# Mixer parameters behind the second feed-forward step, squares and root table behind the evictions, and a router that takes its input block by block

## The chip, the cores and the metric

The kernel runs on one core of a Trainium2 chip. The metric is device time in microseconds for the whole program. Three runs of the kernel before took 1678.73, 1680.14 and 1680.47 us; the median is 1680.14 us.

## The reference

One sequence of 256 positions and width 1024 passes through two blocks, all in fp32. What matters here:

```
x = x + mixer(rms_norm(x, norm1))                      # attention and a gated recurrence
h = rms_norm(x, norm2)
aff = softmax(h @ w_router)                            # 16 experts
gate, idx = top_k(aff.T, 32)                           # each expert takes 32 positions
x = x + scatter(gate * (silu(h[idx] @ w_gate) * (h[idx] @ w_up)) @ w_down)
for l in 0, 1:                                         # second block
    h = x + 0.5 * swiglu(rms_norm(x, ffn1_norm[l]), ...)          # width 2816
    lam = exp(sum(lq1 * lk1)) - exp(sum(lq2 * lk2)) + lam_init    # differential attention
    softplus(-lru_lambda)                                         # recurrence's decay
    h = h + mixer2(rms_norm(h, mix_norm[l]), lam, softplus, ...) @ w_out
    x = h + 0.5 * swiglu(rms_norm(h, ffn2_norm[l]), ...)
out = rms_norm(x, final_norm)
```

## The kernel before

Each engine has its own program, written out by hand in the order in which it runs; semaphores tie them together. x stands in SBUF as two tiles of 128 positions; PSUM has eight banks of 2 KB per partition. Banks 4 to 7 hold the sum that becomes the next x (tile 0 in 4 and 5, tile 1 in 6 and 7), banks 0 to 3 the products of the moment.

Where a part ends and the next begins, the order is always the same (`update_raw`, `norm`, `roots` on ScalarE, `keep_right`, `norm`, `inverses` on VectorE, `turn_raw` on PE). ScalarE copies tile 0 and the left half of tile 1 from PSUM to x (L1052, `keep`), VectorE the right half (L1476). PE transposes x in 16 pieces of 128x128 (L535). The evictions of these transposes multiply by the norm's weight (L1034 on ScalarE, L1457 or L1459 on VectorE); for the second block they also split each value into a high and a low part. The root mean square itself is not needed for that: it is a factor per position and is applied behind the products. For it, ScalarE squares tile 0 and the left half of tile 1 with a running sum (L1043, `squares`), VectorE the right half (L1432); VectorE adds two sums (L1439), ScalarE takes the roots (L1047), VectorE inverts them (L1469). ScalarE and VectorE then write the inverses into two diagonal matrices (`first_diag`, `second_diag`), with which PE spreads them along the columns (L885).

ScalarE holds the table of one set of functions at a time. Loads are put in by the compiler ahead of the first function that needs another set. `sqrt_table()` (L1097) is a small Sqrt on one column whose only use is that such a load comes there and not later. It is run 11 times. Before the change, the squares of tile 0 stand in `update_raw`, between the copy of tile 0 and that of tile 1's left half; the squares of tile 1 are in `roots`.

The router (L772) multiplies each of the 16 transposed pieces (8 blocks of the width by 2 tiles of positions) by 16 columns of `w_router`: tile 0's eight blocks, then tile 1's; the trace shows them as 32 matmul instructions, two to each call. ScalarE evicts blocks 0 to 3, VectorE blocks 4 to 7; the semaphore `xT_done` counts both. The logits are written to bank 0, where the transposed blocks 0 and 1 lay. Then VectorE takes maxima (L1715, L1716), ScalarE the Exp (L1238), and a chain of VectorE and PE picks the positions and gathers the first expert's rows.

The expert loop runs 16 times. SyncE loads each expert's three matrices in six halves of 2 MB (L443) into eight places; a place is loaded again when PE has used it. Eight halves are issued before the first expert starts. ScalarE's loop entry is the one with Exp's table; its body has copies (L1243, L1246, L1251) and one Silu (L1249).

The layer loop runs twice over: a first feed-forward part, the mixer, a second feed-forward part. A feed-forward part has 11 steps of 256 columns. For each of the gate, up and down pieces ScalarE writes a high part (L1259, `hi`), VectorE the low part (L1787, `lo`), and PE takes three products of the parts (L573 to L575 for gate and up, L598 to L600 for down). In a step, ScalarE does: high part of the next gate piece, high part of the next up piece, Silu (L1275), high part of the down piece, high part of the hidden values (L1279). VectorE does: low parts of gate and up, scaling of gate and up by the inverse root (L1806, L1809), their product (L1813), low part of down, low part of the hidden values (L1817). ScalarE's program has steps 0 and 1 written out, then a loop of 4 passes with two steps each, then the last step. VectorE's has a loop of 5 passes and the last step.

Between the second diagonal matrix and the first step of the first feed-forward part stands the work on the mixer's parameters: on VectorE L1838 to L1858 (products of the lambda vectors, a series for the logarithm in softplus), with two Exps of ScalarE between (L1304, L1306). Their results are read in the mixer behind that part.

## Time and profile before

| what | value |
|---|---|
| median of three runs | 1680.14 us |
| profiled execution | 1679.07 us, its span 1677.3 us |
| PE busy | 1588.4 us, 95% of the span |
| PE weight loads | 1320.2 us, 79%, beside the matmuls |
| VectorE busy | 812.5 us, 48% |
| ScalarE busy | 680.6 us, 41% |
| chain that ended last | PE 80%, VectorE 7%, DMA 6%, ScalarE 3% |
| mean granted clock of PE | 0.935 |

The profile is of one execution. Times of its timeline count from the span's start. A row of a timeline gives start and length of an instruction (or of several of one kind, with "x" and their count), the engine, the line of the kernel, the operation, and in brackets how long its engine was idle before it and which instruction of which engine released it. Lengths of neighbours on one engine overlap a little, since an instruction starts before the one ahead of it has left the pipeline. A granted clock of 1.00 is 2.4 GHz, 0.50 is 1.2 GHz. The part with experts ends at about 690 us; layer 0 follows to about 1181 us, layer 1 to about 1670 us.

### The profile page before, as it was taken

To read this page: it belongs to the slowest core of one execution; us is meant where nothing else is said; L and a number is where in the kernel's file an instruction comes from. 1 tells how busy PE (TensorE), PEld (TensorE's weight loads), DVE (VectorE), ACT (ScalarE), POOL (GpSimd) and SP (SyncE) were. 2 spreads that over 40 slices of the span, in tenths; PEclk is the share of its full clock that TensorE was granted. 3 is DMA by queue.
4 is the path that set the end of the run, shared out by engine and by line. 5 is a ranking of instruction groups with operands and counts; after the bars stand their busy time and mean duration, and the time that the engine had idled before them with its cause. 6 is when DMAs were issued, how large, how long until landed. Compare 5 with 4: busy or idle time off the path is not lost.

```text
span 1677.3 us, 26700 instructions
## 1 busy us (share of the span) xinstructions
PE 1588.4 (95%) x10902; PEld 1320.2 (79%) x10902; DVE 812.5 (48%) x1093; ACT 680.6 (41%) x749; POOL 48.0 (3%) x38
## 2 busy tenths in 40 slices
PE   7996879999999988899999999999999999999998
PEld 7895755555555544799999989999899989899997
DVE  4679631111111111555556766555655556766554
ACT  5563231212121212544345655343643454753343
POOL 0006200000000000000000000000000000000000
PEclk9898967878787879899999999999999999999999
DMA  7632479999999999665555336554555546346552
GB/s 235 178 101 76 171 322 429 426 429 428 429 428 428 429 428 428 237 205 196 177 175 176 126 126 221 180 185 166 179 195 179 186 139 202 125 149 203 181 194 75
DMA packets 164073, 400.19 MB, mean 239 GB/s; under 512 B 5752, under 2 KB 136232, under 8 KB 151592
## 3 DMA queue, kind: packets, MB, share of 16 engines
q1 hardware_dynamic: 162824, 397.74, 63.7%
q10 hardware_dynamic: 1184, 1.57, 0.3%
q8 instruction: 42, 0.69, 0.2%
q14 instruction: 23, 0.19, 0.0%
HBM read 398.23 MB, written 1.06 MB: 238 GB/s over the span
## 4 chain that ended last, share of the span: by engine, by line
PE 80%; DVE 7%; DMA 6%; ACT 3%; issue 3%; POOL 0%; SPq 0%; ACTq 0%; DVEq 0%; POOLq 0%
PE ps L573 12%; PE ps L574 12%; PE ps L575 12%; PE ps L804 10%; PE ps L598 6%; PE ps L599 6%; PE ps L600 6%; PE ps L792 5%; PE ps L812 4%; DMA ring<-w_expert_up 4%; PE ps L853 3%; DMA ring<-w_in 2%; ACT w1h_sb L1117 1%; DVE ring L1557 1%; DVE w1l_sb L1505 1%
## 5 line engine op out<-in xcount | busy, mean ns | idle before, releaser
L1787 DVE TENSOR_TENSOR wl_sb<-raw_sb,wh_sb 128x2048 fp32r<-128x2048 f32 x162 | 371.0, 2292 | 322.8 <-ACT wh_sb L1259 322.5
L573 PE MATMUL ps<-xTh_sb,wh_sb 128*128 128x256 f32 x1696 | 482.4, 284 | 9.1 <-DVE xTl_sb L1459 5.7
L574 PE MATMUL ps<-xTl_sb,wh_sb 128*128 128x256 f32 x1696 | 479.9, 283 | 0.0
L575 PE MATMUL ps<-xTh_sb,wl_sb 128*128 128x256 f32 x1696 | 479.8, 283 | 0.0
L1259 ACT ACTIVATE wh_sb<-raw_sb 128x2048 fp32r<-128x2048 f32 x162 | 310.3, 1916 | 322.3 <-PE ps L575 319.2
L573 PEld LDWEIGHTS ps<-xTh_sb,wh_sb 128*128 128x128 f32 x1696 | 325.2, 192 | 12.5 <-DVE xTl_sb L1459 7.0
L574 PEld LDWEIGHTS ps<-xTl_sb,wh_sb 128*128 128x128 f32 x1696 | 325.3, 192 | 1.5
L575 PEld LDWEIGHTS ps<-xTh_sb,wl_sb 128*128 128x128 f32 x1696 | 325.3, 192 | 0.0
L804 PE MATMUL ps<-ring,work 128*32 128x512 f32 x1152 | 155.6, 692 | 7.3 <-DMA ring<-w_expert_up 7.2
L598 PE MATMUL ps<-wh_sb,hidh_sb 128*128 128x512 f32 x384 | 151.2, 394 | 1.2 <-DVE wl_sb L1787 1.2
L599 PE MATMUL ps<-wl_sb,hidh_sb 128*128 128x512 f32 x384 | 149.9, 390 | 0.0
L600 PE MATMUL ps<-wh_sb,hidl_sb 128*128 128x512 f32 x384 | 149.5, 389 | 0.0
L804 PEld LDWEIGHTS ps<-ring,work 128*32 128x32 f32 x1152 | 38.5, 125 | 104.7 <-issue 92.9
L1765 DVE COPY work<-ps 128x512 f32<-128x512 f32 x32 | 31.1, 1048 | 166.9 <-PE ps L804 166.9
L812 PEld LDWEIGHTS ps<-const_sb,work 128*128 128x128 f32 x512 | 85.7, 261 | 13.4 <-issue 13.4
L1251 ACT ACTIVATE work<-ps 128x512 f32<-128x512 f32 x16 | 9.6, 597 | 200.1 <-PE ps L804 200.1
L812 PE MATMUL ps<-const_sb,work 128*128 128x32 f32 x512 | 88.6, 338 | 0.0
L792 PE MATMUL ps<-work,xn_sb 128*128 128x32 f32 x544 | 87.1, 329 | 1.0 <-DVE work L1738 1.0
L792 PEld LDWEIGHTS ps<-work,xn_sb 128*128 128x128 f32 x544 | 85.3, 250 | 1.1 <-issue 1.1
L598 PEld LDWEIGHTS ps<-wh_sb,hidh_sb 128*128 128x128 f32 x384 | 72.2, 188 | 16.3 <-DVE wl_sb L1787 2.0
L600 PEld LDWEIGHTS ps<-wh_sb,hidl_sb 128*128 128x128 f32 x384 | 72.1, 188 | 15.4
L599 PEld LDWEIGHTS ps<-wl_sb,hidh_sb 128*128 128x128 f32 x384 | 72.3, 188 | 13.8 <-issue 0.5
(303 smaller groups left out, 1826.9 us busy)
## 6 DMA issues: line engine op xcount, KB each, us to landing
ring<-w_expert_gate SPq DMA_DIRECT2D x24, 2048.0 KB, 20.7
ring<-w_expert_up SPq DMA_DIRECT2D x24, 2048.0 KB, 22.2
ring<-w_expert_down SPq DMA_DIRECT2D x24, 2048.0 KB, 27.7
raw_sb<-ffn_gate SPq DMA_DIRECT2D x44, 1024.0 KB, 5.2
raw_sb<-ffn_up SPq DMA_DIRECT2D x44, 1024.0 KB, 5.2
raw_sb<-ffn_down SPq DMA_DIRECT2D x44, 1024.0 KB, 4.7
raw_sb<-w_in SPq DMA_DIRECT2D x22, 1024.0 KB, 5.2
ring<-w_in SPq DMA_DIRECT2D x16, 1024.0 KB, 5.8
```

Of the source, the lines that this page charges most:

```text
L573: pe.matmul(to, w_h[:, k, fs], x_h[:, k, :], start=k == 0, stop=False)
L574: pe.matmul(to, w_h[:, k, fs], x_l[:, k, :], start=False, stop=False)
L575: mm = pe.matmul(to, w_l[:, k, fs], x_h[:, k, :], start=False, stop=k == KD - 1)
L598: pe.matmul(to, left_h[:, k, ts], w_h[:, k, ns], start=False, stop=False, skip_group_check=True)
L599: pe.matmul(to, left_h[:, k, ts], w_l[:, k, ns], start=False, stop=False, skip_group_check=True)
L600: mm = pe.matmul(to, left_l[:, k, ts], w_h[:, k, ns], start=False, stop=last and k == 1, skip_group_check=True)
L792: mm = pe.matmul(bank(UP_PS)[:, k * CAP:k * CAP + CAP], xn[:, t, k * P:k * P + P], hot_next[:, t, :], start=t == 0, stop=t == TT - 1)
L804: mm = pe.matmul(bank(b + n)[j * CAP:j * CAP + CAP, :], stationary[:, Q4 * h + j, :], w[:, j, 512 * n:512 * n + 512], start=h == 0, stop=h ...
L812: mm = pe.matmul(bank(b)[:, i * CAP:i * CAP + CAP], src[:, k, :], fold, start=True, stop=True)
L853: mm = pe.matmul(bank(4 + 2 * t + n), back[:, t * P:t * P + P], y4[n], start=False, stop=False, skip_group_check=True)
L1259: nc.scalar.activation(wh[j], raw[j], ACT.Copy).then_inc(sem["w_hi"], 1)
L1787: dve.tensor_tensor(wl[j], raw[j], wh[j].bitcast(F32), ALU.subtract).then_inc(raw_free[j], 1)
```

## The change

1. The router's matmuls run over the blocks in the order 0, 4, 1, 5, 2, 6, 3, 7, both tiles for each block, and wait for each block by itself. The semaphore `xT_done` becomes two, `xT_act` and `xT_dve`, which count single blocks. A first wait for two blocks of ScalarE keeps bank 0 from being written before its transposed blocks are evicted. To stay within the number of semaphores, `gate_sg` and `gate_lf` become one, `gate_log`.
2. The squares of tile 0 move from `update_raw` to the head of `roots`. This holds in all five places: the experts' start and both feed-forward parts of both layers.
3. `sqrt_table()` is taken out before `update_raw` at these five places. The other calls stay.
4. The work on the mixer's parameters becomes a function on both engines, run behind step 1 of the first feed-forward part. VectorE's steps 0 and 1 are now written out before its loop, as on ScalarE.

```
-            pe.wait_ge(sem["xT_done"], 2)
-            for t in range(TT):
-                for k in range(KD):
+            pe.wait_ge(sem["xT_act"], 2)
+            for i in range(KD):
+                k = i // 2 + (KD // 2) * (i % 2)
+                pe.wait_ge(*((sem["xT_dve"], i // 2 + 1) if i % 2 else (sem["xT_act"], i // 2 + 1)))
+                for t in range(TT):
                     mm = pe.matmul(bank(0)[:, t * NE:t * NE + NE], xT[:, k, t * P:t * P + P], router[:, k, :],
-                                   start=k == 0, stop=k == KD - 1)
+                                   start=i == 0 and t == 0, stop=i == KD - 1, skip_group_check=True)
...
                 act.wait_ge(sem["half_done"], half)
                 keep(0, ALL, bank(4, 2))
-                squares(0, ALL, bank(4, 2))
                 act.wait_ge(*done)
                 keep(1, LEFT, bank(6))
 
             def roots(n):
 
+                squares(0, ALL, bank(4, 2))
                 squares(1, LEFT, bank(6))
                 first_root(n)
                 second_root(n)
...
             hi_mixed(2, 4)
-            sqrt_table()
             update_raw(1, 1, (sem["acc_done"], 1))
...
-            def ffn(L, f, free):
+            def ffn(L, f, free, between=lambda: None):
...
                 step(0, 0, first=True)
                 step(1, 1)
+                between()
                 with act.Fori(1, STEPS // 2) as i:
...
             with act.Fori(0, DEPTH2) as L:
-                sqrt_table()
                 hi(buf(0, GATE), nth(L, 0, GATE, 0), (used[0], 1 + PRODUCTS[0] * L))
...
-                act.wait_ge(sem["lru_u"], L + 1)
-                nc.scalar.activation(lc_u, lc_ab, ACT.Exp, scale=-1.0).then_inc(sem["lru_c"], 1)
-                act.wait_ge(sem["d_lamx"], L + 1)
-                nc.scalar.activation(lamv[:, 2:4], lamv[:, 0:2], ACT.Exp).then_inc(sem["d_lame"], 1)
-                ffn(L, 0, (sem["stage_done"], NE + L))
+                def parameters():
+
+                    act.wait_ge(sem["lru_u"], L + 1)
+                    nc.scalar.activation(lc_u, lc_ab, ACT.Exp, scale=-1.0).then_inc(sem["lru_c"], 1)
+                    act.wait_ge(sem["d_lamx"], L + 1)
+                    nc.scalar.activation(lamv[:, 2:4], lamv[:, 0:2], ACT.Exp).then_inc(sem["d_lame"], 1)
+
+                ffn(L, 0, (sem["stage_done"], NE + L), parameters)
...
-                    with dve.Fori(0, STEPS // 2) as i:
+                    step(0, 0)
+                    step(1, 1)
+                    between()
+                    with dve.Fori(1, STEPS // 2) as i:
                         step(0, 2 * i)
                         step(1, 2 * i + 1)
```

On VectorE, `parameters()` holds L1838 to L1858 unchanged, and `ffn(0)` becomes `ffn(0, parameters)`.

## Rows read from the trace of the kernel before

**Rows 1.** The page's slices (40 of 41.9 us): DMA busy, in tenths.
```profile
DMA  7632479999999999665555336554555546346552
```

**Rows 2.** Windows: engines' busy us (instructions), then granted clock, DMA share, GB/s.
```profile
core 0: us, PE busy (x) PEld busy (x) DVE busy (x) ACT busy (x) POOL busy (x), PEclk, DMA share, GB/s
214.80:220.84 6.04, 6.04 (x33) 6.00 (x34) 2.28 (x6) 3.90 (x5) 0.00 (x0) 0.59 1.01 434
240.00:245.00 5.00, 5.00 (x36) 1.28 (x32) 0.00 (x0) 0.91 (x2) 0.00 (x0) 0.68 0.25 52
```

**Rows 3.** SyncE's timeline: start, length, queue, line, transfer, count.
```profile
243.23 2.21 SPq L443 DMA_DIRECT2D ring<-w_expert_up  x2
```

**Rows 4.** PE's and VectorE's timelines at the router; idle time before in brackets.
```profile
214.80 6.04 PE L772 MATMUL ps<-one_sb,xT_sb 128*128 128x16 f32 x32 [1.53 <-DVE xT_sb L1457]
...
213.08 1.66 DVE L1457 TENSOR_SCALAR xT_sb<-ps,one_sb 128x256 f32<-128x256 f32 x4 [0.87 <-PE ps L535]
```

**Rows 5.** ScalarE's timeline at the router.
```profile
212.65 1.57 ACT L1034 ACTIVATE xT_sb<-ps,one_sb 128x256 f32<-128x256 f32 x4 [0.53 <-PE ps L535]
...
215.66 0.29 ACT L1047 ACTIVATE stat<-stat 128x1 f32<-128x1 f32 x1 [0.69 <-DVE stat L1439]
...
217.92 1.28 ACT L1235 ACT_TABLE_LOAD   x1
...
221.30 0.36 ACT L1238 ACTIVATE work<-ps,work,stat 128x16 f32<-128x16 f32 x1 [1.89 <-DVE work L1716]
```

**Rows 6.** ScalarE's timeline where layer 0 begins.
```profile
686.43 1.28 ACT L1097 ACT_TABLE_LOAD   x1 [0.80 <-PE ps L804]
...
687.73 0.20 ACT L1097 ACTIVATE stat<-const_sb 128x1 f32<-128x1 f32 x1
...
690.54 1.01 ACT L1043 ACTIVATE xn_sb<-ps 128x1024 f32<-128x1024 f32 x1
...
691.54 0.60 ACT L1052 ACTIVATE x_sb<-ps 128x512 f32<-128x512 f32 x1
...
697.34 0.65 ACT L1043 ACTIVATE xn_sb<-ps 128x512 f32<-128x512 f32 x1
```

**Rows 7.** Groups by line, ScalarE's table loads: count, busy, mean ns, idle before.
```profile
L1243 ACT ACT_TABLE_LOAD x16 | 20.5, 1283 | 0.3
...
L1097 ACT ACT_TABLE_LOAD x8 | 10.3, 1283 | 4.1 <-issue 2.3 <-DVE stat L1471 1.0 <-PE ps L804 0.8
...
L1275 ACT ACT_TABLE_LOAD x4 | 5.1, 1283 | 0.1
```

**Rows 8.** PE's timeline, layer 0's first feed-forward part, and in its loop.
```profile
686.73 3.67 PE L853 MATMUL ps<-work 128*128 128x512 f32 x8 [0.92 <-DVE work L1777]
...
694.47 0.39 PE L573 MATMUL ps<-xTh_sb,wh_sb 128*128 128x256 f32 x1 [1.10 <-DVE xTl_sb L1459]
...
706.28 0.61 PE L885 MATMUL ps<-diag_sb,xT_sb 128*128 128x128 f32 x4
...
742.66 0.28 PE L573 MATMUL ps<-xTh_sb,wh_sb 128*128 128x256 f32 x1
```

**Rows 9.** VectorE's timeline, layer 0.
```profile
701.40 0.17 DVE L1838 TENSOR_SCALAR work<-work 128x2 f32<-128x2 f32 x1
...
706.25 4.49 DVE L1787 TENSOR_TENSOR wl_sb<-raw_sb,wh_sb 128x2048 fp32r<-128x2048 f32 x2
```

**Rows 10.** PE's list of waits: for whom, us in total, times, longest.
```profile
PE ps L573 <- DVE wl_sb L1787: 3.4, 2, 1.7
```

**Rows 11.** ScalarE's timeline where layer 1 begins.
```profile
1181.40 0.60 ACT L1052 ACTIVATE x_sb<-ps 128x512 f32<-128x512 f32 x1 [0.70 <-PE ps L600]
```

**Rows 12.** The loop of that part: ScalarE's timeline, then VectorE's.
```profile
731.64 1.91 ACT L1259 ACTIVATE wh_sb<-raw_sb 128x2048 fp32r<-128x2048 f32 x1 [3.32 <-PE ps L575]
...
742.28 0.64 ACT L1275 ACTIVATE work<-work 128x512 f32<-128x512 f32 x1 [2.96 <-DVE work L1806]
...
733.58 2.29 DVE L1787 TENSOR_TENSOR wl_sb<-raw_sb,wh_sb 128x2048 fp32r<-128x2048 f32 x1 [2.86 <-ACT wh_sb L1259]
```

More of the change, by code:

```diff
@@ L1035, in norm @@
                                              scale=weight[:, k:k + 1])
-                    if part is not None and k % 2:
+                    if part is None:
+                        a.then_inc(sem["xT_act"], 1)
+                    elif k % 2:
                         a.then_inc(sem["xT_hi"], 1)
-                if part is None:
-                    a.then_inc(sem["xT_done"], 1)
             def squares(t, ns, of):
@@ L1136, in logs @@
                 act.wait_ge(sem["lb_ready"], 2)
-                act.wait_ge(sem["gate_sg"], 2)
+                act.wait_ge(sem["gate_log"], 2)
                 for d in range(2):
@@ L1456, in norm @@
                     if part is None:
-                        v = dve.tensor_scalar(xT[:, k, :], turned, weight[:, k:k + 1], None, ALU.mult)
+                        dve.tensor_scalar(xT[:, k, :], turned, weight[:, k:k + 1], None, ALU.mult).then_inc(sem["xT_dve"], 1)
                     else:
@@ L1462, in norm @@
                             v.then_inc(sem["xT_lo"], 1)
-                if part is None:
-                    v.then_inc(sem["xT_done"], 1)
             def inverse(n, t):
@@ L1535, in sums @@
                 lf = lev_e[0].rearrange("p (d h n) -> p d h n", d=2, h=HH)
-                dve.wait_ge(sem["gate_lf"], d + 1)
+                dve.wait_ge(sem["gate_log"], 2 + d + 1)
                 for h in range(HH):
@@ L1787, in lo, with ffn @@
                     dve.tensor_tensor(wl[j], raw[j], wh[j].bitcast(F32), ALU.subtract).then_inc(raw_free[j], 1)
-                def ffn(f):
+                def ffn(f, between=lambda: None):
                     q, n = STEPS * (2 * L + f), (3 * STEPS + MIX) * f + 2
@@ L1836, in _ @@
                 second_diag(3 * L + 2)
-                ch.link(dve.tensor_scalar(lc_y, pf("lam"), -1.0, None, ALU.mult))
-                dve.tensor_tensor(lc_ab, lc_y, pf("lam"), ALU.max).then_inc(sem["lru_u"], 1)
-                for i, (a, b) in enumerate((("lq1", "lk1"), ("lq2", "lk2"))):
-                    v = dve.tensor_tensor_reduce(lam_j, pf(a), pf(b), 1.0, 0.0, ALU.mult, ALU.add, lamv[:, i:i + 1])
-                    ch.link(v) if i == 0 else v.then_inc(sem["d_lamx"], 1)
-                dve.wait_ge(sem["lru_c"], L + 1)
@@ L1844, in _ @@
-                ch.link(dve.tensor_scalar(lc_den, lc_u, 2.0, None, ALU.add))
-                ch.link(dve.reciprocal(lc_den, lc_den))
-                ch.link(dve.tensor_tensor(lc_z, lc_u, lc_den, ALU.mult))
-                ch.link(dve.tensor_tensor(lc_z2, lc_z, lc_z, ALU.mult))
-                ch.link(dve.tensor_scalar(lc_p, lc_z2, 1.0 / (2 * LOG1P_TERMS - 1), None, ALU.mult))
-                for i in range(LOG1P_TERMS - 2, -1, -1):
-                    ch.link(dve.scalar_tensor_tensor(lc_p, lc_p, 1.0 / (2 * i + 1), lc_z2 if i else lc_z, ALU.add, ALU.mult))
@@ L1851, in _ @@
-                ch.link(dve.tensor_scalar(lc_y, lc_y, 0.0, None, ALU.max))
-                ch.link(dve.scalar_tensor_tensor(lc_p, lc_p, 2.0, lc_y, ALU.mult, ALU.add))
-                dve.tensor_scalar(lc_c, lc_p, -LRU_C, None, ALU.mult)
-                dve.tensor_scalar(lc_n, lc_p, LRU_C, None, ALU.mult).then_inc(sem["lru_b"], 1)
-                dve.wait_ge(sem["d_lame"], L + 1)
-                ch.link(dve.tensor_tensor(lamv[:, 4:5], lamv[:, 3:4], lamv[:, 2:3], ALU.subtract))
-                ch.step(dve.tensor_tensor(lamv[:, 5:6], lamv[:, 4:5], pf("lam0"), ALU.subtract))
@@ L1858, in _, with parameters @@
-                ch.step(dve.tensor_tensor(lamv[:, 6:7], pf("subg"), pf("oml"), ALU.mult))
+                def parameters():
+                    ch.link(dve.tensor_scalar(lc_y, pf("lam"), -1.0, None, ALU.mult))
+                    dve.tensor_tensor(lc_ab, lc_y, pf("lam"), ALU.max).then_inc(sem["lru_u"], 1)
+                    for i, (a, b) in enumerate((("lq1", "lk1"), ("lq2", "lk2"))):
+                        v = dve.tensor_tensor_reduce(lam_j, pf(a), pf(b), 1.0, 0.0, ALU.mult, ALU.add, lamv[:, i:i + 1])
+                        ch.link(v) if i == 0 else v.then_inc(sem["d_lamx"], 1)
+                    dve.wait_ge(sem["lru_c"], L + 1)
+                    ch.link(dve.tensor_scalar(lc_den, lc_u, 2.0, None, ALU.add))
+                    ch.link(dve.reciprocal(lc_den, lc_den))
+                    ch.link(dve.tensor_tensor(lc_z, lc_u, lc_den, ALU.mult))
+                    ch.link(dve.tensor_tensor(lc_z2, lc_z, lc_z, ALU.mult))
+                    ch.link(dve.tensor_scalar(lc_p, lc_z2, 1.0 / (2 * LOG1P_TERMS - 1), None, ALU.mult))
+                    for i in range(LOG1P_TERMS - 2, -1, -1):
+                        ch.link(dve.scalar_tensor_tensor(lc_p, lc_p, 1.0 / (2 * i + 1), lc_z2 if i else lc_z, ALU.add, ALU.mult))
+                    ch.link(dve.tensor_scalar(lc_y, lc_y, 0.0, None, ALU.max))
+                    ch.link(dve.scalar_tensor_tensor(lc_p, lc_p, 2.0, lc_y, ALU.mult, ALU.add))
+                    dve.tensor_scalar(lc_c, lc_p, -LRU_C, None, ALU.mult)
+                    dve.tensor_scalar(lc_n, lc_p, LRU_C, None, ALU.mult).then_inc(sem["lru_b"], 1)
+                    dve.wait_ge(sem["d_lame"], L + 1)
+                    ch.link(dve.tensor_tensor(lamv[:, 4:5], lamv[:, 3:4], lamv[:, 2:3], ALU.subtract))
+                    ch.step(dve.tensor_tensor(lamv[:, 5:6], lamv[:, 4:5], pf("lam0"), ALU.subtract))
+                    ch.step(dve.tensor_tensor(lamv[:, 6:7], pf("subg"), pf("oml"), ALU.mult))
@@ L1859, in _ @@
                 neg_lam, sub_gain = lamv[:, 5:6], lamv[:, 6:7]
-                ffn(0)
+                ffn(0, parameters)
                 lo_mix(0)
```

9 lines of the change are left out of this document (4 added, 5 removed).

## The prediction, made before the changed kernel was run

> **What bounds the kernel now.** I read the forty slices of the page first [rows 1]. From the seventh slice to the sixteenth the DMA engines are nine tenths busy or more: these are the experts, whose weights arrive at the DMA's full rate. Then I read who bounds the rest: the list of waits and PE's timeline, in which PE works almost without a break and has short holes where a feed-forward part begins. So a saving counts in two kinds of place: where it lets the stretch at full DMA rate begin earlier, and where it closes a hole of PE.
>
> The windows show the first place. Eight expert loads are out before the router begins and have arrived by 240 us; from 240 to 245 us the DMA is busy 0.25 of the time [rows 2]. The next load is issued at 243.23 us, when the first expert has used a first buffer [rows 3]. From there 88 loads (16 x 6 less the 8) follow one another. Whatever the router hands over earlier moves that issue, and with it the end of the experts.
>
> **Router, block by block.** Before, the matmuls wait for all eight blocks and start at 214.80 us after 1.53 us idle; 32 of them take 6.04 us [rows 4]. ScalarE evicts its four blocks in 1.57 us from 212.65 us [rows 5]; the second is done at about 213.5. VectorE's first, of four in 1.66 us from 213.08 [rows 4], is done then too. With 0.06 us to be seen (below), PE starts at 213.56 us, 1.24 us earlier. The two evictors together deliver a block every 0.2 us and are three ahead, PE needs 0.22 for one, so no block is late.
>
> The clock enters here. Over these 6.04 us the mean granted clock is 0.59 [rows 2]: some 1.1 us at 1.00 (2.4 GHz), until about 215.9, and the rest at 0.50 (1.2 GHz). With a matmul taking p at the upper level and 2p at the lower, 1.1/p + 4.94/2p = 32 gives p = 0.112 us: 10 fast and 22 slow. If the clock falls at the same moment again, 1.24 us more at the upper level hold 11 matmuls that cost 0.223 each before, and PE ends 2.5 us earlier (218.4). If it falls 1.24 us earlier, PE ends 1.24 us earlier (219.6).
>
> The nine waits in place of one are not free for certain. The trace shows what one costs that PE stands for: VectorE's last block ends at 213.08 + 1.66 = 214.74, PE starts at 214.80 [rows 4], 0.06 us. Nine that are fulfilled already cost between 0 and 9 x 0.06 = 0.5 us. I take 0.1, since no row shows PE slowed by a fulfilled wait.
>
> **The squares that moved behind it.** The squares of tile 0 cost ScalarE 1.00 us from their start to the next start (690.54 to 691.54 [rows 6]). They leave idle time and now stand behind the evictions. There ScalarE waited 0.69 us for VectorE's sum at 215.66 us [rows 5], which covers most: 0.31 remain, and the sum now waits for the later squares, some 0.1 more. Exp's table load then starts at 218.3 instead of 217.92, and with 1.28 us and a first small Exp of 0.2, ScalarE is ready at about 219.8. The real Exp started at 221.30 us, 0.46 after PE's last matmul (214.80 + 6.04). So ScalarE allows 1.5 us of gain, whatever PE does; PE's two cases allow 1.24 to 2.5, less the waits (0.5 at worst). The root instruction taken out here costs nothing: its line has loads in 8 of 11 places [rows 7], and here Sqrt's table is in. Router part: -1.4 us (bounds -0.7 and -1.5). What lies between the Exp and the first expert is a chain with no slack, so this reaches the load at 243.23 and the experts' end.
>
> **First feed-forward part of layer 0.** ScalarE loads the root table from 686.43 us, splits a weight piece, copies tile 0, squares it from 690.54 and only then copies the left half of tile 1 at 691.54 [rows 6]. PE's last expert matmul ended at 686.73 + 3.67 = 690.40 [rows 8]. Without load and squares, the split ends at about 688.4; tile 0 is complete half way through the 3.67, 688.6; its copy (1.0) ends at 689.6, and tile 1's starts at 690.45, 1.09 us earlier. From that copy to the first matmul of the part it is 2.93 us of turning and evicting (691.54 to 694.47), which stays. So the part starts 1.09 us earlier. Bounds: 0.5 (a load is put at the head of the layer loop anyway, and only the squares' absence counts) and 1.1.
>
> **The parameters.** VectorE works on them from 701.40 to 706.25 us [rows 9]; only then comes the low part of the second gate piece, and PE stands for it after the diagonal matmuls (706.28 + 0.61), 1.72 us each in both layers: 3.4 us in two waits [rows 10]. What is late next? On ScalarE, moved 1.09 us forward: squares of tile 0 start where those of tile 1 stood, 697.34 - 1.09 = 696.25 [rows 6]; tile 1 from 697.25 to 697.95; root table (1.28) to 699.25; two roots and the diagonal to 700.2; split of the second gate piece to 702.1; VectorE's low part (2.29) to 704.4. PE reaches it at 706.28 - 1.09 + 0.61 = 705.8. Margin 1.4 us, so both waits go: -3.44 in all. In layer 1 nothing else is gained: tile 1's copy waited 0.70 us for PE, with load and squares done [rows 11]. The second feed-forward parts gain nothing either: their root instruction loads no table, and their squares move from one idle stretch into another.
>
> **Their new place.** Behind the second step VectorE does 4.85 us of work where the steady steps leave it idle 2.86, at 733.58 [rows 12]. The next low gate piece comes some 2 us late and ends at 737.9 in the old times; PE takes it up at 742.66 [rows 8]. Hidden, with 4.8 us to spare; uncovered, it would cost 2 us in each layer.
>
> A second cost is not in the diff. The expert loop, entered with Exp's table and left with Silu's, loads a table in each of its 16 passes ahead of a plain copy [rows 7], and again ahead of Silu. The feed-forward loops, entered with Silu's, have none: 4 loads at their line, one ahead of each part [rows 7]. Now the first part's loop is entered with Exp's table. I expect two loads in each of its 4 passes, 16 in two layers, 20.5 us of ScalarE. The expert loop's loads ran ahead of the wait behind them (idle 0.3 us over all 16 [rows 7]), so they use the idle time there: 3.32 us before the gate split, 2.96 before Silu [rows 12]. 1.28 fits into each. Cost 0, with 1.7 us left.
>
> On a switch, the row shows 1.28 us from 686.43 and the next instruction on that line at 687.73 [rows 6], nothing between. The Trainium skill, "ScalarE: Activation LUTs", section "What ACT_TABLE_LOAD costs", adds a drain of about 1.38 us to each switch, 2.66 in all. By that rule the margin of 1.7 would be 0.3 and that of 1.4 nothing: the same sum, but the slower rival below would be near. The trace shows no such drain here.
>
> **The sum.** -1.4 (router) - 1.09 (layer 0's start) - 3.44 (parameters) = -5.93 us. The profiled execution took 1679.07 us (span 1677.3), so 1673.1; the median shown is 1.07 above it, so 1674.2 us.
>
> **Rivals.**
> (a) The router's gain is lost: spent in the waits, or the DMA takes it back, which over some 430 us at full rate needs only 0.3%. For it: nine waits, a longer ScalarE chain. Against: the DMA stands nearly idle until 243 [rows 2, 3]. Sum -4.5: 1675.6.
> (b) PE's wait stays because the second gate piece is late through ScalarE (squares and root table ahead of its split), against a margin of 1.4. If half of it stays in both layers and the start gains 0.5: -1.4 - 0.5 - 1.7 = -3.6, 1676.5; if all stays, 1678.2.
> (c) Slower: the loads inside the loop stand on the path, in each of 8 passes and both places, as they would if a load waited with the instruction it precedes. It decides once the idle time there falls under 1.28 us. Price 16 x 1.28 = 20.5: 1680.1 - 5.9 + 20.5 = 1694.7. Against: the expert loop's loads run ahead of their waits.
> (d) It does not do what it says: another producer is as late as the one removed in every place, a load returns at the loop's head, and nothing moves: 1680.
>
> **Chances.** Forecast 0.66, (a) 0.13, (b) 0.10, (c) 0.05, (d) 0.06. A measurement of this kernel tells about 0.2% (3.4 us) from no change, so faster means under 1676.8: the forecast, (a), and a third of (b), 0.82; within, 0.12; slower, (c) and a hundredth of scatter, 0.06. The likeliest one's own range follows from its bounds, 0.7 to 1.5 and 0.5 to 1.1: 1674.1 to 1675.5, and 0.8 for the scatter of the runs on both sides. For 8 in 10 I reach on to (a) and (b), and 1 us lower for a clock that stays up longer: 1672.4 to 1678.
>
> **What would show it.** Router: its first matmul near 213.6, the Exp near 219.9, the first reissued load near 241.8. Layer 0: the copy of tile 1's left half directly when PE ends, the first matmul 2.93 us later. Both layers: no wait for the low part behind the diagonal matmuls. In the loop: table loads ahead of the gate split and of Silu, and PE's pace unchanged. It is wrong if the experts end at 690 again, if PE stands behind the second step, or if its matmuls in the loop have holes behind a table load.

## The result and the profile after

| | before | changed |
|---|---|---|
| median | 1680.11 us (six runs, 1678.73 to 1681.86) | 1671.96 us (six runs, 1670.67 to 1674.84) |
| ratio | | 0.9954, interval 0.9944 to 0.9964 |
| profiled execution | 1679.07 us, span 1677.3 | 1674.84 us, span 1673.0 |

The change gains 8.15 us. The forecast was 5.93 us, to 1674.2, with a range from 1672.4 to 1678: the direction is right, the size is not, and the time lies 0.4 us below the range. The ratio's interval, 6.0 to 9.4 us of gain, begins just above the forecast. The profiled execution of the changed kernel is the slowest of its six, so the pair of profiles alone shows only 4.3 us. The same kernel measured once more (called "again" below) had a median of 1672.37 us and a profiled execution of 1672.57 us, span 1670.8.

Different executions reach the router at different times, in a stretch whose code the change leaves alone: ScalarE's copy of tile 1's left half starts at 211.52 us before and at 212.96 in the profile after, 1.44 us later, and anywhere from 210.62 to 214.90 us in the 18 profiles of this document. This scatter is in every median below. So all times at the router and of the experts are counted here from the start of that copy. First the router after, ScalarE's timeline:

```profile
212.96 0.60 ACT L1054 ACTIVATE x_sb<-ps 128x512 f32<-128x512 f32 x1 [1.77 <-PE ps L600]
214.09 1.57 ACT L1036 ACTIVATE xT_sb<-ps,one_sb 128x256 f32<-128x256 f32 x4 [0.53 <-PE ps L535]
215.53 1.04 ACT L1045 ACTIVATE xn_sb<-ps 128x1024 f32<-128x1024 f32 x1
...
217.10 0.66 ACT L1049 ACTIVATE stat<-stat 128x1 f32<-128x1 f32 x2
217.67 2.04 ACT L1234 ACTIVATE xn_sb<-x_sb,stat 128x1024 f32<-128x1024 f32 x1
219.73 1.28 ACT L1236 ACT_TABLE_LOAD   x1
221.02 0.20 ACT L1236 ACTIVATE stat<-const_sb 128x1 f32<-128x1 f32 x1
221.13 0.35 ACT L1239 ACTIVATE work<-ps,work,stat 128x16 f32<-128x16 f32 x1
```

The squares stand behind the evictions now (215.53). The wait of 0.69 us for VectorE's sum [rows 5] is gone, the roots (217.10) follow at once. The Exp comes 0.11 us behind the small first Exp and no longer waits, where it had waited 1.89 us before: ScalarE has become the one that is late. PE's and SyncE's timelines, and one window over the 32 matmuls (the columns are those of [rows 2]):

```profile
214.98 4.63 PE L774 MATMUL ps<-one_sb,xT_sb 128*128 128x16 f32 x32 [0.27 <-ACT xT_sb L1036]
...
242.47 2.03 SPq L443 DMA_DIRECT2D ring<-w_expert_up  x2
...
214.98:219.61 4.63, 4.63 (x33) 4.59 (x34) 3.65 (x11) 4.59 (x9) 0.00 (x0) 0.79 1.00 425
```

The matmuls take 4.63 us at a mean granted clock of 0.79, in place of 6.04 at 0.59 [rows 2, 4]. At the start of layer 0 (PE's and ScalarE's timelines):

```profile
687.31 1.91 ACT L1260 ACTIVATE wh_sb<-raw_sb 128x2048 fp32r<-128x2048 f32 x1 [0.94 <-PE ps L806]
689.46 1.03 ACT L1054 ACTIVATE x_sb<-ps 128x1024 f32<-128x1024 f32 x1 [0.24 <-PE ps L855]
691.18 0.60 ACT L1054 ACTIVATE x_sb<-ps 128x512 f32<-128x512 f32 x1 [0.69 <-PE ps L855]
...
687.47 3.67 PE L855 MATMUL ps<-work 128*128 128x512 f32 x8 [0.92 <-DVE work L1779]
694.11 0.39 PE L573 MATMUL ps<-xTh_sb,wh_sb 128*128 128x256 f32 x1 [1.19 <-DVE xTl_sb L1463]
...
705.92 0.61 PE L887 MATMUL ps<-diag_sb,xT_sb 128*128 128x128 f32 x4
706.28 0.37 PE L573 MATMUL ps<-xTh_sb,wh_sb 128*128 128x256 f32 x1
```

No table load stands ahead of the split. ScalarE waits for PE before the copy (0.69), where it had squares to do [rows 6]. From the end of the experts (687.47 + 3.67 = 691.14) to the first matmul it is 2.97 us, where it was 4.07. Behind the diagonal matmuls the next product starts 0.36 us after they start, with no wait. In the kernel before it came 2.32 us after them (they start at 706.28 [rows 8]), and PE's clock stayed at its upper level behind it (PE's timeline, then a window):

```profile
708.60 0.38 PE L573 MATMUL ps<-xTh_sb,wh_sb 128*128 128x256 f32 x1 [1.72 <-DVE wl_sb L1787]
...
708.60:712.00 3.40, 3.40 (x28) 3.40 (x29) 3.35 (x3) 2.23 (x5) 0.00 (x0) 1.00 0.56 186
```

The new place of the parameters, VectorE's and ScalarE's timelines:

```profile
728.31 0.16 DVE L1845 TENSOR_SCALAR work<-work 128x2 f32<-128x2 f32 x1
...
732.18 0.15 DVE L1865 TENSOR_TENSOR work<-work 128x1 f32<-128x1 f32 x1
732.69 2.29 DVE L1789 TENSOR_TENSOR wl_sb<-raw_sb,wh_sb 128x2048 fp32r<-128x2048 f32 x1 [0.36 <-ACT wh_sb L1260]
...
729.45 1.28 ACT L1260 ACT_TABLE_LOAD   x1
735.06 1.92 ACT L1260 ACTIVATE wh_sb<-raw_sb 128x2048 fp32r<-128x2048 f32 x1 [2.41 <-PE ps L575]
737.00 1.28 ACT L1276 ACT_TABLE_LOAD   x1
739.94 0.64 ACT L1276 ACTIVATE work<-work 128x512 f32<-128x512 f32 x1 [1.66 <-DVE work L1808]
```

And the loads in the loop, the groups by line (as [rows 7]):

```profile
L1276 ACT ACT_TABLE_LOAD x12 | 15.4, 1283 | 0.2
L1260 ACT ACT_TABLE_LOAD x8 | 10.3, 1283 | 0.4
```

Eight loads more at Silu's line and eight at the weight split's, as counted ahead. Each stands in front of idle time that is left over (2.41 and 1.66 us).

### The profile page after: what moved, and what is told of

Its sections match the earlier page's. It is cut to its first block, busy times and chain, and to the rows that moved or that the text cites. A ratio compares the mean times of both kernels' runs of the same rounds, so it can differ in the third digit from the quotient of the medians.

```text
span 1673.0 us, 26702 instructions
## 1 busy us (share of the span) xinstructions
PE 1593.8 (95%) x10902; PEld 1326.0 (79%) x10902; DVE 812.9 (49%) x1093; ACT 701.4 (42%) x760; POOL 47.0 (3%) x38
## 3 DMA queue, kind: packets, MB, share of 16 engines
q10 hardware_dynamic: 1184, 1.57, 0.3%
## 4 chain that ended last, share of the span: by engine, by line
PE 83%; DVE 6%; DMA 4%; ACT 3%; issue 2%; POOL 0%; SPq 0%; DVEq 0%; ACTq 0%; POOLq 0%
PE ps L573 13%; PE ps L575 12%; PE ps L574 12%; PE ps L806 11%; PE ps L598 6%; PE ps L599 6%; PE ps L600 6%; PE ps L794 5%; PE ps L814 5%; PE ps L855 3%; DMA ring<-w_in 2%; DMA ring<-w_expert_up 2%; ACT w1h_sb L1119 1%; DVE ring L1559 1%; DVE w1l_sb L1507 1%
```

## The landmarks of every profile

In this kernel the way from the router to the end can be cut at four places, and each profile gives four lengths. All are read from timelines, in us. "Exp", "load" and "end" count from the start of ScalarE's copy of tile 1's left half at the router: the router's Exp, the landing of the last expert load for which PE waits, the end of PE's last expert matmul. "Tail" is end less load. "Start" is from that end to layer 0's first matmul. "Hole" is from the start of the diagonal matmuls to the next product (layer 0 / layer 1). The last column is the rest of layer 0: from its first product behind the hole to ScalarE's copy of tile 1's left half where layer 1 begins.

| kernel | median | Exp | load | tail | end | start | hole | layer 0 |
|---|---|---|---|---|---|---|---|---|
| before | 1680.1 | 9.78 | 456.66 | 22.22 | 478.88 | 4.07 | 2.32 / 2.32 | 472.80 |
| changed, again | 1672.4 | 8.17 | 455.04 | 22.27 | 477.31 | 2.98 | 0.37 / 0.36 | 472.77 |
| parameters alone | 1676.1 | 9.83 | 456.57 | 22.23 | 478.80 | 4.06 | 0.36 / 0.37 | 472.80 |
| router alone | 1676.8 | 7.80 | 454.51 | 20.63 | 475.14 | 4.07 | 2.32 / 2.33 | 472.83 |
| squares and table alone | 1682.4 | 10.10 | 456.92 | 23.90 | 480.82 | 2.96 | 2.38 / 2.38 | 474.30 |
| without parameters | 1679.7 | 8.17 | 454.52 | 20.62 | 475.14 | 2.97 | 2.39 / 2.38 | 474.27 |
| without router | 1675.4 | 9.19 | 455.95 | 22.28 | 478.23 | 2.97 | 0.37 / 0.36 | 472.78 |
| without squares and table | 1671.7 | 7.81 | 454.09 | 20.63 | 474.72 | 4.06 | 0.36 / 0.36 | 472.78 |
| the last with one spare copy | 1675.7 | 8.69 | 455.50 | 22.27 | 477.77 | 4.06 | 0.37 / 0.37 | 472.77 |
| the same with two | 1676.4 | 9.60 | 456.49 | 22.22 | 478.71 | 4.07 | 0.37 / 0.37 | 472.83 |

In the first profile of the changed kernel the end is at 478.18, with no wait for a load in the last expert. Against before, "again" sums up as -1.57 (end), -1.09 (start), -1.95 and -1.96 (holes), together -6.57. Measured from the copy to the end of the span it is (1670.8 - 211.57) - (1677.3 - 211.52) = -6.55 us. So the four places hold all of what this pair of profiles shows. It is 1.6 us less than the 8.15 between the medians: the profiled execution before lies 1.04 us below its median, and that of "again" 0.61 above the first median after. Where they arise, neither of the two profiles shows.

## The experiments: each part alone, and all but one

Three edits of the changed kernel take its three parts back, (i) the router's, (ii) the squares and the root table, (iii) the parameters:

```
             turn_raw(1)
-            pe.wait_ge(sem["xT_act"], 2)
+            pe.wait_ge(sem["xT_act"], KD // 2)
+            pe.wait_ge(sem["xT_dve"], KD // 2)
+            for t in range(TT):
+                for k in range(KD):
...
                 keep(0, ALL, bank(4, 2))
+                squares(0, ALL, bank(4, 2))
...
             hi_mixed(2, 4)
+            sqrt_table()
...
-                ffn(L, 0, (sem["stage_done"], NE + L), parameters)
+                parameters()
+                ffn(L, 0, (sem["stage_done"], NE + L))
```

`sqrt_table()` comes back in all three places of the program where it was taken out, and VectorE's side of the parameters goes back too, with its first two steps in the loop again. First the changed kernel once more, with none of the three edits.

> The changed kernel once more, for a second profile and more times. Theory 1 (the sum of -5.9 us is right step by step, and the -8.15 between the medians holds some 2 us of scatter between executions in the stretch of the experts): a median near 1674, or a profile in which the experts' stretch (from the copy of tile 1's left half to the end of the last expert) is some 2 us shorter than the 478.2 us of the first. Theory 2 (a step is worth more than its term): the median stays near 1672, -8 against before, and the feed-forward parts show the same gaps as the first profile.

1672.37 us, ratio 0.9957 (0.9944 to 0.9971). The gain stands. The router's matmuls alone, (ii) and (iii) taken back:

> The kernel before with only the router's block order and its two semaphores. Theory 1: the copy to Exp distance falls from 9.78 to about 8.5 us and the time by 1.4. Theory 2 (the router's earlier end is worth more, through the experts): -3 to -4. Rival (a) of the prediction: 0.

1676.75 us, ratio 0.9985 (0.9975 to 0.9996). Between the medians it is about 3.5 us for a forecast of 1.4; by the ratio it is 2.5, with an interval from 0.7 to 4.2 that holds 1.4, so the times alone do not settle it. The profile is clearer: the Exp is 1.98 us earlier, the landing of the last load 2.15 us, the tail 1.59 us shorter, and the experts end 3.74 us sooner.

The squares and the root table alone, (i) and (iii) taken back:

> The kernel before with only the squares of tile 0 moved and the root table's instruction removed. Theory 1: layer 0 starts 1.1 us earlier, the router's Exp is not later as PE is the later one there; -1.1 us. If the moved squares still bound something: 0.

1682.43 us, ratio 1.0012 (1.0003 to 1.0021): slower, though layer 0 starts 1.11 us sooner behind the experts. Two things in the profile account for it: a longer tail (23.90), and the last column, 474.30 in place of 472.80. PE's timeline of this kernel, behind the hole in layer 0, and two windows:

```profile
706.50 0.61 PE L886 MATMUL ps<-diag_sb,xT_sb 128*128 128x128 f32 x4
708.88 0.39 PE L573 MATMUL ps<-xTh_sb,wh_sb 128*128 128x256 f32 x1 [1.77 <-DVE wl_sb L1789]
709.34 0.28 PE L573 MATMUL ps<-xTh_sb,wh_sb 128*128 128x256 f32 x1
709.70 0.28 PE L573 MATMUL ps<-xTh_sb,wh_sb 128*128 128x256 f32 x1
710.08 0.42 PE L573 MATMUL ps<-xTh_sb,wh_sb 128*128 128x256 f32 x1
710.72 0.41 PE L573 MATMUL ps<-xTh_sb,wh_sb 128*128 128x256 f32 x1
...
708.88:710.08 1.20, 1.20 (x10) 1.20 (x11) 1.20 (x1) 1.18 (x3) 0.00 (x0) 0.97 0.00 0
710.08:713.40 3.32, 3.32 (x18) 3.32 (x17) 2.84 (x4) 2.12 (x3) 0.00 (x0) 0.50 0.93 318
```

A round of three products takes 0.36 us until 710.08, then 0.64. The granted clock is 0.50 there (1.2 GHz) for 3.3 us, where the kernel before has 1.00. It happens in layer 1 too, and costs 1.5 us each time: around the holes this part of the change removes 1.1 us and pays 3.0.

The parameters alone, (i) and (ii) taken back:

> The kernel before with only the parameters behind the second step (VectorE's two steps written out). Theory 1: two PE waits of 1.72 us gone, -3.4 us. Theory 3 (the extra is here, in something the list of PE's waits does not show): -5 to -6. The rival with table loads on the path: slower.

1676.12 us, ratio 0.9978 (0.9969 to 0.9987): 4.1 us. The holes shrink from 2.32 to 0.36 and 0.37, 1.96 us each, 3.9 together; nothing else in the table moves. Next, each pair. Without the parameters, (iii) taken back:

> The changed kernel with the parameters back in their old place (and VectorE's steps in the loop again). Theory 4 (new: behind PE's hole for the second gate piece the granted clock falls to 0.50 for some 3.3 us in many executions, which costs 1.5 us beside the hole itself; with the squares moved it falls nearly always, as in the profile of squares_only): the gains of router and layer start (-2.7) are given back by two falls, about 0 to -1 against before; its profile shows L573 to L575 0.21 us apart behind the hole. Theory 1 (no fall, only the two holes of 1.96): -2.7.

1679.73 us, ratio 0.9992 (0.9983 to 1.0001): 7.4 to 7.8 us above the two medians of the changed kernel, nearly twice what the parameters alone are worth. The holes are 2.39 and 2.38 and the clock falls behind both: 2 x 2.02 for the holes and 2 x 1.5 for the clock make 7.0. From the copy on, its profile is only 4.8 us longer than that of "again", since its experts end 2.17 us sooner (475.14): this profile has the short tail.

Up to the end of the experts this kernel runs the changed kernel's program, line for line; the two differ only in layer 0 and layer 1. So there are three profiles of the changed kernel's experts, which end at 478.18, 477.31 and 475.14.

Without the squares and the table, (ii) taken back:

> The changed kernel with squares and root table back in their old places. Theory 4: router -1.6 to -2, holes -3.9, falls avoided about -1: -6.5 to -7, and the profile shows PE's clock at 1.00 at both layers' starts. Theory 1: -5.5. The router's Exp, no longer behind the squares, comes 7.8 us after the copy of tile 1, not 8.17.

1671.68 us, ratio 0.9947 (0.9931 to 0.9963). The 1.09 us at layer 0's start are not there, and the kernel is as fast as the whole change. What it has in their place is an Exp 0.36 us earlier (7.81 against 8.17: no squares behind the evictions) and the short tail.

Without the router's part, (i) taken back:

> The changed kernel with the router waiting for all eight blocks again, tile by tile. Theory 4: -1.1 (layer 0's start) - 3.9 (holes) - 1 (falls avoided): -6. Theory 1: -5.0. If the squares behind the evictions now hold up the Exp: 0.3 us less.

1675.42 us, ratio 0.9959 (0.9945 to 0.9974): 3.0 to 3.5 us above the changed kernel by the medians; the interval overlaps with that of the changed kernel, and the experts' end (478.23) is only 0.05 and 0.92 us behind the ends in the latter's two profiles. Its Exp stands at 9.19 and that of the squares alone at 10.10, though their order is one and the same there. The 32 matmuls last 5.36 us in the one and 6.27 in the other (6.04 before): the clock falls 5.1 us behind the copy in the one and 4.2 in the other, so this moment differs from one execution to the next, and it alone is worth up to 0.9 us at the Exp while PE is the one that is late.

The kernel before itself, once more:

> The kernel before again, for a second profile. Theory 4: its clock behind the two holes is at 0.50 for a while in one or both layers, and then its time lies 1.5 or 3 us above 1679. Theory 1: clock 1.00 at both places whatever its time.

1680.26 us. In its profile the Exp stands at 9.59, the load at 456.46, the tail is 22.24, the end at 478.70: 0.2 us and less from the first profile of it, in each of the four.

## The experiments: why is the router worth more than its time?

The tail in the table has three lengths, 20.6, 22.2 to 22.3 and 23.90, and nothing between. Its instructions are the same. Its windows, for "without squares", before, and the squares alone:

```profile
665.87:686.50 20.63, 19.71 (x120) 11.48 (x120) 4.86 (x9) 4.94 (x6) 0.00 (x0) 0.83 0.89 322
```

```profile
668.18:690.40 22.22, 21.30 (x120) 13.77 (x120) 4.87 (x9) 4.93 (x6) 0.00 (x0) 0.77 0.82 294
```

```profile
667.84:691.74 23.90, 22.98 (x122) 14.71 (x123) 6.12 (x9) 3.91 (x4) 0.00 (x0) 0.71 0.77 272
```

PE is idle 0.92 us in each; the mean granted clock is 0.83, 0.77 and 0.71. The clock at its lower level explains the steps. Windows inside this stretch, in the same order, and for the first two kernels also one behind the first reloads, 28.4 to 31.6 us behind the copy (without squares first):

```profile
673.70:680.40 6.70, 6.70 (x33) 3.38 (x36) 0.71 (x4) 0.00 (x0) 0.00 (x0) 0.50 0.99 324
673.30:683.40 10.10, 10.10 (x49) 8.14 (x52) 1.10 (x4) 0.00 (x0) 0.00 (x0) 0.50 0.91 320
672.50:686.00 13.50, 13.50 (x65) 9.62 (x68) 1.10 (x4) 0.00 (x0) 0.00 (x0) 0.50 0.71 254
...
240.20:243.10 2.90, 2.90 (x32) 0.81 (x28) 0.00 (x0) 1.39 (x2) 0.00 (x0) 1.00 0.43 96
240.00:243.10 3.10, 3.10 (x20) 0.80 (x16) 0.00 (x0) 0.00 (x0) 0.00 (x0) 0.50 0.02 5
```

In all 18 profiles one low stretch begins in the last expert, 461.5 to 462.6 us behind the copy, whenever the load landed; it lasts about 7, 10 or 14 us. PE is busy all through it. 10.1 us of it in place of 6.7 are 3.4 more at half the clock and cost 1.7: that is the step. Theory: the router hands over time, and if enough is handed over, the tail loses such a spell. Rival: PE's new order, not the time, does it. The test takes the time away again and leaves the order:

```
             act.wait_ge(sem["rstd_ready"], 3)
+            for spare in (g4, u4):
+                nc.scalar.activation(spare.rearrange("p k q -> p (k q)"), bank(4, 2), ACT.Copy)
```

> no_squares (router and parameters changed) with two unused copies of 1024 columns on ScalarE ahead of the Exp's table load, 1.8 us that put the router's Exp back to about 9.7 us behind the copy of tile 1, where the kernel before has it. PE's order in the router is the new one. Theory 4 with time alone (the router is worth what it hands over earlier, 2 us, and the rest of its 3.6 is in how the experts' end meets PE's clock): 2 to 4 us slower than no_squares, so about 1674 to 1676. Theory 5 (the gain is in PE's new order itself): stays at 1672.

The Exp goes back by 1.79 us. 1676.42 us, ratio 0.9977 (0.9967 to 0.9986): 4.7 us lost (the ratios, 0.9977 and 0.9947, say 5.0), and the kernel is where the parameters alone are (1676.1). The order is worth nothing by itself. Half of it, one spare copy:

> Router's matmuls and parameters changed, squares as before, and one unused 1,024-column ScalarE copy ahead of the router's Exp table load (late2 had two and moved Exp by 1.79 us and the time by 4.7). Exp goes back by 0.9 us. Theory A (steps: the tail after the last awaited expert load lasts 20.6 or 22.2 us, and which one is set by when that load lands): the landing comes 0.9 to 1.1 us later, at about 455.1 us behind tile 1's copy, the tail is 22.2 us long, and the time is about 2.6 us above no_squares, 1674.3. Theory B (the time handed over counts in proportion, without a step): half of what late2 lost, 2.3 us, with a tail between the two lengths, or 0.9 us with a tail of 20.6 (1672.6).

The Exp goes back by 0.88 us, the load by 1.41, to 455.50; the tail is the long one, 22.27:

```profile
670.40 1.93 PE L806 MATMUL ps<-ring,work 128*32 128x512 f32 x16 [1.65 <-DMA ring<-w_expert_up]
```

```profile
670.40:692.67 22.27, 21.36 (x120) 12.64 (x120) 4.87 (x9) 4.94 (x6) 0.00 (x0) 0.77 0.84 294
```

1675.73 us, ratio 0.9977 (0.9968 to 0.9986): 4.05 us above the kernel without the copies, and the end of the experts 3.05 us later in the profile. The median lies above both theories' times (1674.3, and 1674.0 at most) and does not tell them apart. The tail does: in proportion it would have been between the two lengths, and it is the long one, as theory A had it. The landing moved more than A expected (1.41 for 0.9 to 1.1). Over all the profiles here that wait for a load in the last expert, the tail is 20.6 where the load lands at 454.52 or earlier, 22.2 where it lands between 455.0 and 456.7, and 23.9 at 456.92.

The landing itself has a smaller step of the same kind. The low stretch that begins at the router, 4.2 to 5.2 us behind the copy, has ended by 28.4 us behind it in without squares and goes on to 31.6 in before (the last two windows above). In the seven profiles in which it ends early (first changed, router alone, without parameters, without squares, and the three of the better version below) the first reload is issued 21.3 to 21.7 us behind the Exp, in the other eleven 21.8 to 21.9. So the landing can gain up to 0.6 us more than the Exp does. It fits the spare copy: the low stretch is the long one again, and the landing goes back by 0.5 us more than the Exp. What decides how long such a stretch lasts, the runs do not show.

## The experiments: when does the clock fall behind the hole?

Does the hole's length do it? In the kernels with a fall it is 2.38 to 2.39, and TensorE was idle 1.77 to 1.78 us in it; in before and router alone it is 2.32 to 2.33, idle 1.71 to 1.72. First, three spare VectorE instructions of two columns behind the parameters of the kernel before:

```
                 ch.step(dve.tensor_tensor(lamv[:, 6:7], pf("subg"), pf("oml"), ALU.mult))
+                for spare in (lc_den, lc_u, lc_y):
+                    dve.tensor_scalar(spare, lc_z, 1.0, None, ALU.mult)
```

> The kernel before with three small spare operations (two columns each, about 0.08 us each) behind the parameters on VectorE, which lengthen PE's hole in each layer by about 0.2 us. Theory 4 (with a slightly longer hole PE's granted clock falls to 0.50 behind it, 1.5 us each time, as in squares_only and no_params, where the hole was 0.06 us longer): 0.4 + 3 = 3.4 us slower than before, and the profile shows the fall in both layers. Theory 1: 0.4 slower.

1680.76 us, ratio 1.0007 (0.9999 to 1.0016). They lengthen the hole only to 2.35 (idle 1.75), since nothing is linked to them, and no fall follows in its profile. The test did not reach the length it wanted. (Two of its twelve executions took 1684.8 and 1685.8 us; without a profile nobody can say whether the clock fell in them.) So one term more in the series, which is linked (`LOG1P_TERMS` 8 to 9 in before):

> The kernel before with one more linked term in the series of the mixer's parameters (9 instead of 8): the hole ahead of the second gate piece grows by about 0.2 us in each layer. Theory A (the granted clock falls behind such a hole once TensorE was idle for a little longer than the 1.72 to 1.74 us of before): the clock is 0.50 for some 3.3 us behind the hole in both layers, each costs 1.5 us, and the time is 1680.3 + 0.4 + 3.0 = 1683.7. Theory B (the fall in the kernels with the moved squares comes from something else in their order): only the holes' own 0.4 us, 1680.7.

1682.63 us, ratio 1.0017 (1.0007 to 1.0026): 2.7 us above before, where the hole's own growth is 0.4 (2.51 and 2.52). PE's timeline in layer 0, then windows in layer 1, behind its hole:

```profile
707.11 0.61 PE L885 MATMUL ps<-diag_sb,xT_sb 128*128 128x128 f32 x4
709.62 0.39 PE L573 MATMUL ps<-xTh_sb,wh_sb 128*128 128x256 f32 x1 [1.90 <-DVE wl_sb L1787]
710.08 0.28 PE L573 MATMUL ps<-xTh_sb,wh_sb 128*128 128x256 f32 x1
...
1200.00:1202.00 2.00, 2.00 (x11) 2.00 (x10) 2.00 (x2) 1.13 (x1) 0.00 (x0) 0.50 0.44 105
1202.00:1204.00 2.00, 2.00 (x13) 2.00 (x13) 1.73 (x3) 1.53 (x2) 0.00 (x0) 0.66 1.09 383
```

In layer 0 there is no fall, though TensorE was idle for 1.90 us; in layer 1, after 1.91, the clock is 0.50 for some 3 us, and that layer's rest is 1.5 us longer (480.31 against 478.84 from the product to the end). So a hole made longer alone can bring a fall into the kernel before, with no part of the change in it; but the length does not decide alone. The other way round, the squares' part with one term less (`LOG1P_TERMS` 8 to 7):

> squares_only with one term of the parameters' series left out (7 instead of 8; the series is computed less closely): the hole shrinks by about 0.2 us to some 2.2 us. Theory A: no fall of the clock behind the holes, 0.4 + 3.0 us below squares_only (1682.4), that is 1679.0, with 1.1 us below before from layer 0's start. Theory B: 0.4 us below squares_only, 1682.0.

1679.65 us, ratio 1.0000 (0.9991 to 1.0009), 2.8 us below the squares' part with all terms. The holes are 2.19 and 2.20 (idle 1.58 and 1.59), the clock stays, the layer takes 472.78 again, and the tail is 22.23. The time is 0.7 us above theory A's 1679.0, whose 1.1 us from layer 0's start are in the profile (2.97).

Over all profiles with this hole: idle up to 1.75 us, no fall in 10 holes; 1.77 to 1.91 us, a fall in five of six. These are the profiled executions; why the sixth had none is open.

## The experiments: a better version?

The table says what to try: keep the 1.09 us at layer 0's start, but not pay 0.36 us for the squares at the router, where Exp is on the path. Tile 0's squares stay ahead of tile 1's copy at the router alone:

```
                 keep(0, ALL, bank(4, 2))
+                if isinstance(n, int) and n == 1:
+                    squares(0, ALL, bank(4, 2))
...
-                squares(0, ALL, bank(4, 2))
+                if not (isinstance(n, int) and n == 1):
+                    squares(0, ALL, bank(4, 2))
```

> The changed kernel with the squares of tile 0 at the router alone back in ScalarE's idle time before the evictions. The Exp, 8.17 us behind the copy of tile 1, comes at 7.8 as in no_squares; layer 0 still starts 1.1 us earlier: 0.4 us faster than the changed kernel, 1671.5. If the step did not bound anything: the same.

> The changed kernel with tile 0's squares kept ahead of tile 1's copy at the router alone, as in best1. If best1's 1671.1 us is its own: 1671.1 again, 0.7 to 1.3 us below the changed kernel. If the difference is scatter: anywhere from 1671 to 1672.4.

1671.10 us, ratio 0.9947 (0.9934 to 0.9960), and the second time 1671.58, ratio 0.9950 (0.9936 to 0.9963). Exp stands at 7.80 and 7.81, the tails are short (end at 474.69 and 475.05), the start is 2.96 and 2.97. Both medians lie below both of the changed kernel (1671.96, 1672.37), by 0.4 to 1.3 us, but the intervals overlap with its 0.9944 to 0.9964. The profile's lengths say better; the times don't separate them.

Then also ScalarE's scaling of tile 0 (2.04 us at 217.67 above) moved behind the router's Exp:

> best1 with ScalarE's scaling of tile 0 (2.04 us) moved behind the router's Exp, and so Exp's table load ahead of it. The Exp then follows PE's last matmul by 0.46 us, at about 7.3 us behind the copy of tile 1 instead of 7.8. The rows are first read by the gather 9 us later, so nothing waits for them: 0.5 us faster than best1, 1671.

1671.52 us, ratio 0.9954 (0.9939 to 0.9969). Exp comes 0.55 us earlier (7.25), the end only 0.09 (474.60). What Exp wins there is spent before the first expert, and the times show nothing.

## Why the prediction missed

**Router, until the Exp: right.** "Again" has PE's first matmul at 213.59 us (forecast 213.56), the Exp at 219.74 (219.9), the first reissued load at 241.65 (241.8), with its copy at 211.57 against 211.52 before. The gain at the Exp is 1.61 us for a bound of 1.5, and ScalarE sets it, as worked out: with the squares out of the way Exp comes another 0.36 us earlier. For PE it was the first of the two cases of the clock: in "again" the granted clock is 1.00 from 213.59 to 215.85 and 0.50 from 216.00 on, so it falls when it did before, and PE ends at 218.53 (forecast 218.4).

**The step that failed: the router's term of 1.4, by "so this reaches the load at 243.23 and the experts' end".** The gain at the Exp was handed on one to one, with no term for PE's clock behind it. The runs show more than that at the experts' end: 3.74 us in the profile of router alone for 1.98 at the Exp, 4.08 in without squares (against parameters alone) for 2.02, and by medians 3.0 to 3.5 (without router less changed), 3.5 (router alone) and 4.4 (parameters alone less without squares), each uncertain by about 1.5. Two steps stand in its place. The first reload, and with it the landing of the last awaited load, gains up to 0.6 us more than the Exp where the low stretch of the clock that begins at the router ends sooner: 2.48 for 2.02 in without squares, 1.41 for 0.88 with the spare copy, but 1.62 for 1.61 in "again". And the tail behind the landing is 1.6 us shorter where its low stretch is the shorter one. That time and not PE's new order does this, the spare copies show.

For the changed kernel itself the step is not as clear. In the three profiles of its experts they end 0.70, 1.57 and 3.74 us sooner than before: one long tail without a wait, one long tail, one short. In the first, the reload came early (29.51 us behind the copy; 31.71 before), but PE's granted clock was 0.50 from 610.4 to 630.6 us, where no low stretch of the other profiles lasts over 14 us between the router's own and the last expert, and its experts ended late. If most executions have the short tail, the medians fit roughly: the changed kernel about equal to the one without its squares, 7 us and more below the one without parameters, 3 below the one without the router's part. How many have it was not counted, so the size of the router's share in the 8.15 stays open.

The rest of the miss is not one of mechanism. Against the profiled execution the forecast was 1673.1 us, and "again" had 1672.57. It moved 6.5 us from profile to profile for a forecast of 5.93, and 0.47 of the difference is at the holes, 0.17 at the router. The prediction then put the 1.07 us between the profile before and its median on top unchanged; the changed kernel's profile "again" lies only 0.20 above its own median. A short tail in some executions and the scatter on the way to the router can both make that difference, and the runs do not tell them apart. So how far the time went below the range is in part chance.

The range named the clock "that stays up longer" and gave it 1 us below. It is a step of 1.6, and one can stand on the better side of it.

**Layer 0's start: right.** -1.09 forecast, 4.07 to 2.97 or 2.98 in every profile with the squares moved.

**The parameters: right in kind, a term 0.5 us too small.** Both waits go and nothing else is late. But they were priced at PE's wait, 1.72 us each [rows 10]. The 0.61 us of the diagonal matmuls is a length with its end modelled; the next product can start 0.36 us behind their start, so the hole was 2.32 - 0.36 = 1.96 us, twice. In later forecasts I would take from start to start.

**Their new place and the 16 loads: right.** 728.31 to 732.33 us on VectorE, loads exactly where counted, PE's pace unchanged (472.80 to 472.77 us over the layer). The Trainium skill, "ScalarE: Activation LUTs", section "What ACT_TABLE_LOAD costs", would put a drain of about 1.38 us beside each. The trace after disagrees, as that of before did, and the measurement decides: the load of 1.28 us at 219.73 is followed by the next instruction at 221.02, 1.29 us later.

**Rivals.** (a), the router's gain lost, fell: it grew in the runs that isolate it, and was at least 0.7 us at the experts' end in each profile of the changed program. (b), the hole stays because ScalarE is late, fell. (c), loads on the path, fell: the 16 loads are there, with 2.41 and 1.66 us of idle time left behind them, and the rest of layer 0 takes the same time. (d) fell. None of them had that the parts depend on each other: the squares' part costs about 2 us while the hole is there, and gains 1.1 at layer 0's start once the parameters have closed it. That a hole which lasts 0.06 us longer could cost 3 us in clock was nowhere in the argument, and the change was spared it because it closes that hole.

## What to carry to other kernels

A gain ahead of a long stretch is not handed on one to one: look at what lies behind it for places where PE's clock changes level, and give the sum a step there, in both directions. Price a closed hole from start to start of PE's instructions, not by the wait that the profile names. Where executions reach the changed part at times that scatter by 4 us, count lengths from a landmark behind that scatter, in several profiles, and don't rest a size on two medians. And test parts in pairs, not only alone: a part that measures slower alone can be harmless, or needed, beside the part that removes what it hurts.

## What the runs showed of the hardware

- The same 120 or so matmuls of the last expert's tail take 20.6, 22.2 or 23.9 us, with nothing between, at a mean granted clock of 0.83, 0.77 or 0.71. A stretch at 0.50 begins in it at nearly the same time behind the router in all these profiles (461.5 to 462.6 us) and lasts about 7, 10 or 14 us.
- Behind a hole in which TensorE was idle for 1.77 to 1.91 us, the clock went to its lower level for some 3 us in five of six cases, about 1.2 us after work had begun again in the case shown, and cost 1.5 us; up to 1.75 us it did so in none of 10.
- Three VectorE instructions of two columns, linked to nothing, lengthened PE's hole by 0.03 us together; one linked term of the series lengthened it by 0.19.
- A loop entered with another table than the one it ends with has two table loads in every pass (8 passes). They cost nothing here: ScalarE was still idle for 2.41 and 1.66 us behind them, and PE's time over the layer was unchanged.
